# A two-layer hybrid decoder step on one core: the zero fills of two DRAM scratch tensors, moved from GpSimd's queue to ScalarE's and written from a smaller source

## The chip, the cores and the metric

The kernel runs on one core of a Trainium2 chip. The metric is the device time of one execution in microseconds (us), the median over several runs. An execution can also be recorded by the hardware profiler; all rows below come from one such recording.

## The reference

One inference step over 256 new prompt tokens and 8 sample tokens (264 columns in all, width 1024), in float32. Each sub-layer has an RMS norm before it and a residual add behind it.

- Layer 0: an HGRN2 gated linear recurrence (projection `x @ w_in` to 4 x 1024, recurrence over 8 heads with a 128 x 128 state each, output projection), then a dense SwiGLU, `(silu(x @ w1) * (x @ w3)) @ w2`, with an inner width of 3584.
- Layer 1: a gated convolution of width 3 (input projection to 3 x 1024, output projection), then an expert SwiGLU: a router picks 2 of 8 experts for each token, each expert being a SwiGLU of the same inner width 3584, and the two results are added with softmax weights.
- At the end a final norm. Outputs are the tokens and the new recurrence and convolution states.

## The kernel before

The kernel is written by hand for each engine, with semaphores between them; each engine runs its own list of instructions in order. An engine that issues a DMA does so as one instruction of that list.

**Weights.** SyncE loads every weight matrix in chunks of 2 MB into `raw`, which has three slots (`chunk`, L313). A chunk of a w1, w3 or projection matrix is made of pieces of 2 KB in each row, 1024 of them. Each chunk is then split in two *pieces* (of 128 x 2048 numbers). ScalarE copies a piece to a rounded high part `whi` (L510 in `hi`, L683 in `hi_rel`), and VectorE subtracts it from the raw numbers to get the low part `wlo` (L878). TensorE multiplies high by high, high by low and low by high (L1556 to L1558), so each matrix product is made of three. Before the expert layer `whi` and `wlo` have three buffers. A slot of `raw` is loaded again when `wlo` of both its pieces is done; ScalarE starts on a piece when its buffer is free, which TensorE signals with `used`. `split_to(n)` on an engine's list emits the split instructions of all pieces before n that aren't emitted yet.

**Around the change.** The output projection of the recurrence ends layer 0's mixer. After it ScalarE makes the squares of the new residual, TensorE sums them, and ScalarE takes the root (`root("ffn0")`, L538). By then pieces up to number 21 are split. The dense SwiGLU starts with `P0 = 2 * C_FFN = 20`: pieces 20 and 21 are the first block of w1, pieces 22 and 23 the first of w3. TensorE's order is piece 20, the sum of squares in between, pieces 21, 22, 23, and then the later blocks, seven in all. On ScalarE the lines behind `root("ffn0")` are:

```python
            root("ffn0")
            P0 = 2 * C_FFN
...
            split_to(P0 + 4)
            ffn_silu(0)
            split_to(P0 + 6)
            ffn_high(0, None)
```

**The scratch tensors.** The expert layer gathers tokens by expert. `xg_rows` and `y_rows` are tensors in DRAM with 8 x 384 rows of 1024 numbers (12.6 MB each): each expert has 384 slots. GpSimd scatters each token's row to two slots of `xg_rows` (L481); one block of 128 slots at a time is then loaded, run through the expert's weights, and stored to `y_rows` (L848), and at the end each token's two rows are gathered back (L492). A first block of 128 slots is always run for each expert; further blocks only if an expert has more than 128 tokens. The fills write zeros to all slots first.

**The fills before.** GpSimd waits for the end of the layer-0 output split (`xl_out`), clears `zeros`, a tile of 128 x 2048 numbers that lies in memory which the convolution uses later, and issues twelve DMAs of 2 MB in turn to `xg_rows` and `y_rows`, each one waited for before the next (L471). Each contiguous piece of the source is 8 KB. VectorE waits for all of them before it writes `ue`, at the convolution's start (L1284), and GpSimd waits for them before the scatter.

Of the kernel before, what the change touches and what calls it, by code (L numbers as in the profile page):

```python
# [18 lines left out]
F32 = mybir.dt.float32  # L19
# [4 lines left out]
P = 128  # L24
# [8 lines left out]
def build(nc, x_prompt, x_sample, state_hgrn, state_conv, norm_mix, norm_ffn, norm_final,  # L33
# [3 lines left out]
    D = x_prompt.shape[2]  # L37
    TP = x_prompt.shape[1]
    B = x_sample.shape[0]
    T = TP + B  # L40
# [8 lines left out]
    FB = FF // FW  # L49
    E = moe_router.shape[2]  # L50
# [12 lines left out]
    SLOTS = 3 * P  # L63
# [7 lines left out]
    with ExitStack() as ctx:  # L71
        top = [(nc.sbuf_base + 63) // 64 * 64]

        def at(name, shape, dt, offset):
            return nc.alloc_sbuf_tensor_at(name, shape, dt, offset=offset)

        def size(shape, dt):
            n = 2 if dt == BF16 else 4
            for s in shape[1:]:
                n *= s  # L80
            return (n + 31) // 32 * 32

        def keep(name, shape, dt=F32):
            t = at(name, shape, dt, top[0])
            top[0] += size(shape, dt)
            return t
# [16 lines left out]
        before_bf = keep("before_bf", [P, P], BF16)  # L103
        ones_bf = keep("ones_bf", [P, P], BF16)
        iota = keep("iota", [P, P])
        VN = {"mix0": 0, "mix1": 8, "ffn0": 16, "ffn1": 24, "final": 32, "lb0": 40, "lb1": 48,
              "lb2": 56, "gn": 64, "cw0": 72, "cw1": 80, "cw2": 88}
        NV = 96
# [9 lines left out]
        R0 = top[0]  # L118
        assert R0 + 88000 < nc.sbuf_usable_end, (R0, nc.sbuf_usable_end)

        def region(offset, *specs):
            out = []
            for name, shape, dt in specs:
                out.append(at(name, shape, dt, offset))
                offset += size(shape, dt)
                assert offset <= nc.sbuf_usable_end, (name, offset)
            return out, offset
# [22 lines left out]
        def st_of(h):  # L150
# [10 lines left out]
        (fh, fl, fs, fx, fh_last, fl_last), _ = region(  # L161
            R0, ("fh", [P, 4, T], F32R), ("fl", [P, 4, T], F32R), ("fs", [P, 4, T], F32),
            ("fx", [P, 4, T], F32), ("fh_last", [P, 4, T], F32R), ("fl_last", [P, 4, T], F32R))
        (zeros,), o = region(R0 + 6 * size([P, 4, T], F32), ("zeros", [P, 2 * D], F32))
        assert o <= Z1
        UE = 2 + TP + 3 * B
        (zc, ue, yc, cg, cgr), o = region(
            R0, ("zc", [P, 2 * DT, T], F32), ("ue", [P, DT, UE], F32),
# [24 lines left out]
                                          ("back2", [P, TT, D], F32), ("yrows", [P, TT, D], F32))  # L193
        xg_rows = nc.dram_tensor("xg_rows", (E * SLOTS, D), F32).ap()
        y_rows = nc.dram_tensor("y_rows", (E * SLOTS, D), F32).ap()

        FILL = E * SLOTS // (FB - 1)
        assert FILL * (FB - 1) == E * SLOTS and FILL % (2 * P) == 0

        def bufs(q):  # L200

# [8 lines left out]
        def sem(name):  # L210
            if name not in sems:
                sems[name] = ctx.enter_context(nc.semaphore(name))
            return sems[name]
# [12 lines left out]
        for n in uses:  # L226
            if "@" in n:
                n, group = n[:-2], int(n[-1])
# [197 lines left out]
        @block.gpsimd  # L426
        def _(pool):
            g = nc.gpsimd
            made = sem("pool_made")
            g.memset(ident[:, :], 0.0).then_inc(made, 1)  # L430
            g.memset(ones[:, :], 1.0).then_inc(made, 1)
            g.memset(causal[:, :], 1.0).then_inc(made, 1)
            g.memset(before[:, :], 1.0).then_inc(made, 1)
            g.memset(eps[:, :], EPS).then_inc(made, 1)
            g.iota(iota[:, :], [[1, P]], base=0, channel_multiplier=0,
                   allow_small_or_imprecise_dtypes=True).then_inc(made, 1)
            pool.wait_ge(made, 6)
            g.affine_select(out=ident[:, :], in_=ident[:, :], compare_op=ALU.not_equal, fill=1.0,
                            base=0, pattern=[[-1, P]], channel_multiplier=1).then_inc(made, 1)

            c3 = causal[:, :].rearrange("p (c t) -> p c t", t=CH)
            g.affine_select(out=causal[:, :], in_=causal[:, :], compare_op=ALU.is_ge, fill=0.0,
                            base=0, pattern=[[1, P]], channel_multiplier=-1).then_inc(made, 1)
            g.affine_select(out=before[:, :], in_=before[:, :], compare_op=ALU.is_gt, fill=0.0,
                            base=0, pattern=[[1, P]], channel_multiplier=-1).then_inc(made, 1)
            pool.wait_ge(made, 9)
            g.affine_select(out=c3, in_=c3, compare_op=ALU.is_ge, fill=0.0,
                            base=0, pattern=[[-CH, CPB], [0, CH]], channel_multiplier=1
                            ).then_inc(sem("consts"), 1)

            g.memset(pb[:, :, :], 0.0).then_inc(sem("pb_cleared"), 1)
            pool.wait_ge(sem("banded"), 1)
            pool.wait_ge(sem("kv_low"), 2)
            pool.wait_ge(sem("turned1"), 1)
            for u in range(2 * DT):
                h, j = u // 2, u % 2
                if u >= 2:
                    pool.wait_ge(sem("outer_mm"), u - 1)
                g.tensor_tensor(vbd[:, j, :, :],
                                vs[:, h, :].bitcast(F32).unsqueeze(1).to_broadcast([BR, 4, P]),  # L460
                                band[:, 4 * j:4 * j + 4].unsqueeze(2).to_broadcast([BR, 4, P]),
                                ALU.mult).then_inc(sem("vbd_ready"), 1)


            pool.wait_ge(sem("xh_out"), 2)
            pool.wait_ge(sem("xl_out"), 2)
            g.memset(zeros[:, :], 0.0).then_inc(sem("zeros_made"), 1)
            pool.wait_ge(sem("zeros_made"), 1)
            for i in range(FB - 1):
                for n, dst in enumerate((xg_rows, y_rows)):  # L470
                    g.dma_start(dst[FILL * i:FILL * (i + 1), :].rearrange("(p r s) n -> p r (s n)", p=P, s=2),  # L471
                                zeros[:, :].unsqueeze(1).to_broadcast([P, FILL // P // 2, 2 * D])
                                ).then_inc(sem("zero_filled"), 16)
                    pool.wait_ge(sem("zero_filled"), 16 * (2 * i + n + 1))

            pool.wait_ge(sem("zero_filled"), 32 * (FB - 1))
            pool.wait_ge(sem("idx_ready"), 1)
            for t in range(TT):
                pool.wait_ge(sem("xs_ready"), t + 1)
                for choice in range(2):  # L480
                    g.indirect_dma_start(  # L481
                        out=xg_rows[:, :],
                        out_offset=bass.IndirectOffsetOnAxis(ap=idx[0:rows[t], choice, t:t + 1], axis=0),
                        in_=xs[0:rows[t], t, :], in_offset=None).then_inc(sem("dispatched"), 16)
            pool.wait_ge(sem("dispatched"), 2 * TT * 16)
            g.dma_start(xg[:, :], xg_rows[0:P, :]).then_inc(sem("first_rows_loaded"), 16)


            pool.wait_ge(sem("all_stored"), 1)
            for t in range(TT):  # L490
                for choice, dst in ((0, back1), (1, back2)):
                    g.indirect_dma_start(  # L492
                        out=dst[0:rows[t], t, :], out_offset=None, in_=y_rows[:, :],
                        in_offset=bass.IndirectOffsetOnAxis(ap=idx[0:rows[t], choice, t:t + 1], axis=0)
                        ).then_inc(sem(f"returned{t}"), 16)
# [3 lines left out]
        def _(act):  # L499
# [36 lines left out]
            def root(which):  # L536
                act.wait_ge(sem("ss_done_" + which), 1)
                a.activation(rs[:, :], ss_bank(which)[:, 0:T], ACT.Sqrt, bias=eps[:, :],  # L538
                             scale=1.0 / D).then_inc(sem("rs_" + which), 1)
# [84 lines left out]
            for c in range(8):  # L624
# [3 lines left out]
                n = 4 * IN_ORDER[c]  # L628
# [29 lines left out]
            for j in range(2):  # L658
# [2 lines left out]
                high_half("ffn0", j)  # L661
                squares("ffn0", j)
            root("ffn0")

            P0 = 2 * C_FFN

# [97 lines left out]
            for j in range(2):  # L764
                act.wait_ge(sem("xt_turned"), j + 1)
                for t in range(TT):
                    r = rows[t]
# [87 lines left out]
            for t in range(TT):  # L855
                r = rows[t]
# [9 lines left out]
        def _(dve):  # L866
# [25 lines left out]
            def vec(name, d):  # L892
                return vecs[:, VN[name] + d:VN[name] + d + 1]

# [42 lines left out]

            l = [vecs[:, VN[f"lb{i}"]:VN[f"lb{i}"] + DT] for i in range(3)]
            then(v.tensor_tensor(lbs[:, 3, :], l[0], l[1], ALU.max))
# [151 lines left out]
            def low_out(j):  # L1091
# [5 lines left out]
            then(v.tensor_tensor(router[:, :, :], router[:, :, :],  # L1097
                                 vecs[:, VN["ffn1"]:VN["ffn1"] + DT].unsqueeze(2).to_broadcast([P, DT, E]),
                                 ALU.mult))
            dve.sem_inc(sem("router_scaled"), 1)  # L1100
            for i in range(3):
                n = slice(32 * i, 32 * i + 32)
# [177 lines left out]

            S0 = 2 + TP
            ues = ue[:, :, S0:UE].rearrange("p d (b r) -> p d b r", r=3)
            dve.wait_ge(sem("zero_filled"), 32 * (FB - 1))
            v.memset(ue[:, :, 0:2], 0.0).then_inc(sem("ue_ready"), 1)  # L1284
            v.tensor_copy(ues[:, :, :, 0:2], bufT[:, :, :, :]).then_inc(sem("ue_ready"), 1)
            zb, zcc = zc[:, 0:DT, :], zc[:, DT:2 * DT, :]
            n = UE - 2
            for c in range(6):
                p = 2 * (C_CIN + c)
# [214 lines left out]
            for t in range(TT):  # L1504
                r = rows[t]
# [8 lines left out]
            for t in range(TT):  # L1514
                r = rows[t]
# [448 lines left out]
```

## Time and profile before

| what | value |
|---|---|
| median of 3 runs | 1670.2 us (1669.38 to 1672.1) |
| the profiled execution's own time | 1669.38 us |
| its span, first to last instruction | 1667.6 us |
| TensorE busy | 1547.7 us (93%) |
| VectorE busy | 1255.2 us (75%) |
| ScalarE busy | 924.9 us (55%) |
| GpSimd busy | 46.8 us (3%) |
| mean granted TensorE clock | 0.951 |

The profile divides the execution in stages: recurrence up to about 262 us, the dense SwiGLU from there to about 517 us, convolution and routing to about 668 us, and then the eight experts. A busy share is not yet a limit: what counts in each stage is which wait ends last there. PE in a row is TensorE's matmul side, DVE is VectorE, ACT is ScalarE, POOL is GpSimd and SP is SyncE; an engine name with a q is its queue of instructions that aren't counted as busy. An arrow `<-` behind a time names what ended the idle time.

### The profile page before, as it was taken

What the parts mean: (1) busy time and instruction counts of PE and PEld (TensorE: products, weight loads), DVE (VectorE), ACT (ScalarE), POOL (GpSimd) and SP (SyncE); (2) the same over time, 40 slices, a digit from 0 to 9 for tenths busy, and PEclk for the clock granted to TensorE, in tenths of its full rate; (3) what the DMA queues carried; (4) which work ended last, traced back from release to release, by engine and by line L of the source; (5) the groups of instructions that cost most, each with busy time, mean ns of one, the idle gap of its engine ahead of it and who ended that gap; (6) DMA issues with size and microseconds to landing.
All of it is one profiled execution on the core that took longest, in us unless ns stands there. A gap on an engine that the chain in (4) does not pass through costs nothing.

```text
span 1667.6 us, 22483 instructions
## 1 busy us (share of the span) xinstructions
PE 1547.7 (93%) x8718; PEld 1353.4 (81%) x8719; DVE 1255.2 (75%) x936; ACT 924.9 (55%) x645; POOL 46.8 (3%) x57
## 2 busy tenths in 40 slices
PE   6987889999997992999999999999999999999992
PEld 6987779999997991788888778888888888878882
DVE  5994467565566754788888888888888888888883
ACT  4411124334333333677767667777777677667761
POOL 0002010000000002000000000000000000000001
PEclk9996669999998996999999999999999999999997
DMA  7525138897452644799999999999999999999972
GB/s 249 184 101 170 45 102 328 337 373 272 163 190 104 212 155 178 276 353 386 362 366 366 369 361 374 380 367 377 371 387 382 358 383 371 369 376 373 376 295 92
DMA packets 209768, 484.98 MB, mean 291 GB/s; under 512 B 5514, under 2 KB 23018, under 8 KB 206652
## 3 DMA queue, kind: packets, MB, share of 16 engines
q1 hardware_dynamic: 202504, 448.49, 73.8%
q0 software_dynamic: 4688, 30.02, 4.5%
q10 hardware_dynamic: 2532, 5.84, 1.0%
q8 instruction: 32, 0.52, 0.1%
q14 instruction: 12, 0.10, 0.0%
HBM read 446.97 MB, written 37.40 MB: 290 GB/s over the span
## 4 chain that ended last, share of the span: by engine, by line
PE 63%; DMA 13%; DVE 12%; issue 6%; ACT 4%; POOL 1%; ACTq 0%; DVEq 0%; SPq 0%; POOLq 0%
DMA raw<-in_moe_w 12%; PE Q L1895 12%; PE Q L1851 8%; PE Q L1853 8%; PE Q L1852 8%; PE Q L1556 8%; PE Q L1557 7%; PE Q L1558 7%; DVE wlo L878 5%; ACT whi L747 3%; PE Q L1669 1%; PE Q L1880 1%; DVE pb L1076 1%; PE Q L1642 1%; DVE pb L989 1%
## 5 line engine op out<-in xcount | busy, mean ns | idle before, releaser
L878 DVE TENSOR_TENSOR wlo<-raw,whi 128x2048 fp32r<-128x2048 f32 x414 | 941.0, 2289 | 228.8 <-ACT whi L747 140.9
L747 ACT ACTIVATE whi<-raw 128x2048 fp32r<-128x2048 f32 x336 | 635.4, 1916 | 266.1 <-DMA raw<-in_moe_w 225.8
L1851 PE MATMUL Q<-whi,xgh 128*128 128x512 f32 x896 | 359.0, 401 | 3.0 <-DVE xgl L1450 2.8
L1853 PE MATMUL Q<-whi,xgl 128*128 128x512 f32 x896 | 354.0, 395 | 0.0
L1852 PE MATMUL Q<-wlo,xgh 128*128 128x512 f32 x896 | 352.8, 394 | 0.0
L1556 PE MATMUL Q<-xh,whi 128*128 128x264 f32 x1024 | 298.6, 292 | 20.5 <-DVEq L1045 8.0
L1557 PE MATMUL Q<-xl,whi 128*128 128x264 f32 x1024 | 296.9, 290 | 0.0
L1558 PE MATMUL Q<-xh,wlo 128*128 128x264 f32 x1024 | 295.5, 289 | 0.0
L1556 PEld LDWEIGHTS Q<-xh,whi 128*128 128x128 f32 x1024 | 198.7, 194 | 22.4 <-issue 11.9
L1851 PEld LDWEIGHTS Q<-whi,xgh 128*128 128x128 f32 x896 | 169.6, 189 | 39.9 <-DVE xgl L1450 2.8
L1853 PEld LDWEIGHTS Q<-whi,xgl 128*128 128x128 f32 x896 | 169.3, 189 | 38.4
L1852 PEld LDWEIGHTS Q<-wlo,xgh 128*128 128x128 f32 x896 | 169.7, 189 | 36.2
L1557 PEld LDWEIGHTS Q<-xl,whi 128*128 128x128 f32 x1024 | 198.7, 194 | 0.1
L1558 PEld LDWEIGHTS Q<-xh,wlo 128*128 128x128 f32 x1024 | 198.2, 194 | 0.0
L1895 PE MATMUL Q<-whi,hth 128*128 128x512 f32 x448 | 177.5, 396 | 3.4 <-DVE htl L1474 3.3
L1895 PE MATMUL Q<-whi,htl 128*128 128x512 f32 x448 | 176.7, 394 | 0.0
L1895 PE MATMUL Q<-wlo,hth 128*128 128x512 f32 x448 | 176.0, 393 | 0.0
L683 ACT ACTIVATE whi<-raw 128x2048 fp32r<-128x2048 f32 x36 | 68.8, 1910 | 90.2 <-PE Q L1558 90.2
L510 ACT ACTIVATE whi<-raw 128x2048 fp32r<-128x2048 f32 x42 | 79.3, 1907 | 67.5 <-PE Q L1558 64.5
L1895 PEld LDWEIGHTS Q<-whi,hth 128*128 128x128 f32 x448 | 84.5, 189 | 24.9 <-issue 3.0
L1895 PEld LDWEIGHTS Q<-whi,htl 128*128 128x128 f32 x448 | 84.4, 188 | 18.9
L1895 PEld LDWEIGHTS Q<-wlo,hth 128*128 128x128 f32 x448 | 84.3, 188 | 18.5
(228 smaller groups left out, 1163.2 us busy)
## 6 DMA issues: line engine op xcount, KB each, us to landing
raw<-in_moe_w SPq DMA_DIRECT2D x168, 2048.0 KB, 10.0
raw<-in_ffn_w SPq DMA_DIRECT2D x21, 2048.0 KB, 10.5
raw<-in_hgrn_w_in SPq DMA_DIRECT2D x8, 2048.0 KB, 8.2
xg_rows<-zeros POOLq DMA_DIRECT2D x6, 2048.0 KB, 10.7
y_rows<-zeros POOLq DMA_DIRECT2D x6, 2048.0 KB, 12.0
raw<-in_conv_w_in SPq DMA_DIRECT2D x6, 2048.0 KB, 8.4
raw<-in_hgrn_w_out SPq DMA_DIRECT2D x2, 2048.0 KB, 8.4
st<-in_state_hgrn SPq DMA_DIRECT2D x8, 512.0 KB, 5.5
```

What stands on the lines that cost most here:

```text
L510: a.activation(whi[:, buf, :], raw[:, slot, PW * half:PW * (half + 1)], ACT.Copy).then_inc(hi_done, 1)
L683: a.activation(whi[:, base % SPLIT, :], raw[:, n % RAW, PW * (base % 2):PW * (base % 2 + 1)], ACT.Copy).then_inc(hi_done, 1)
L747: a.activation(bufs(q)[0], raw[:, n % RAW, PW * (q % 2):PW * (q % 2 + 1)], ACT.Copy).then_inc(hi_done, 1)
L878: v.tensor_tensor(low, raw[:, slot, PW * half:PW * (half + 1)], high.bitcast(F32), ALU.subtract).then_inc(lo_done, 1)
L989: then(v.reciprocal(pb[:, hs_, :], pa[:, hs_, :]))
L1556: t_.matmul(out, w[wslice], xhi, start=start, stop=False, **kw)
L1557: t_.matmul(out, w[wslice], xlo, start=False, stop=False, **kw)
L1558: return t_.matmul(out, lo[wslice], xhi, start=False, stop=stop, **kw)
L1851: t_.matmul(out, xgh[:, kt, :], high[:, w], start=(kt == 0), stop=False)
L1852: t_.matmul(out, xgh[:, kt, :], low[:, w], start=False, stop=False)
L1853: mm = t_.matmul(out, xgl[:, kt, :], high[:, w], start=False, stop=(kt == DT - 1))
L1895: mm = t_.matmul(out, lhs[:, f, :], rhs[:, w], start=(begin and f == 0 and lhs is hth and rhs is high), stop=(last and f == 3 and lhs is h ...
```

## The change

The twelve fills on GpSimd's queue go, with their memset, their waits and the tile `zeros`. A new tile `zrow` of 128 x 256 numbers, in memory of its own, is cleared by GpSimd at the program's start. ScalarE issues nine DMAs from it right behind `root("ffn0")`: one for all of `xg_rows`, and one for each expert's second and third block of `y_rows`. The first block of `y_rows`, which a store always covers, is not filled any more. Each contiguous piece of the source is now 1 KB, repeated over the destination. VectorE's wait at the convolution's start is gone, and GpSimd's wait before the scatter counts the nine.

```diff
@@ keep
+        zrow = keep("zrow", [P, D // 4])
@@ region
-        (zeros,), o = region(R0 + 6 * size([P, 4, T], F32), ("zeros", [P, 2 * D], F32))
@@ gpsimd, constants
             g.memset(eps[:, :], EPS).then_inc(made, 1)
+            g.memset(zrow[:, :], 0.0).then_inc(sem("zrow_made"), 1)
@@ gpsimd, behind the samples' outer products
-            pool.wait_ge(sem("xh_out"), 2)
-            pool.wait_ge(sem("xl_out"), 2)
-            g.memset(zeros[:, :], 0.0).then_inc(sem("zeros_made"), 1)
-            pool.wait_ge(sem("zeros_made"), 1)
-            for i in range(FB - 1):
-                for n, dst in enumerate((xg_rows, y_rows)):
-                    g.dma_start(dst[FILL * i:FILL * (i + 1), :].rearrange("(p r s) n -> p r (s n)", p=P, s=2),
-                                zeros[:, :].unsqueeze(1).to_broadcast([P, FILL // P // 2, 2 * D])
-                                ).then_inc(sem("zero_filled"), 16)
-                    pool.wait_ge(sem("zero_filled"), 16 * (2 * i + n + 1))
-
-            pool.wait_ge(sem("zero_filled"), 32 * (FB - 1))
+            pool.wait_ge(sem("zero_filled"), 16 * (E + 1))
             pool.wait_ge(sem("idx_ready"), 1)
@@ scalar, behind root("ffn0")
+            act.wait_ge(sem("zrow_made"), 1)
+            act.dma_start(xg_rows.rearrange("(p r) (q n) -> p (r q) n", p=P, q=4),
+                          zrow[:, :].unsqueeze(1).to_broadcast([P, E * SLOTS // P * 4, D // 4])
+                          ).then_inc(sem("zero_filled"), 16)
+            for e in range(E):
+                act.dma_start(y_rows[e * SLOTS + P:(e + 1) * SLOTS, :].rearrange(
+                    "(p r) (q n) -> p (r q) n", p=P, q=4),
+                    zrow[:, :].unsqueeze(1).to_broadcast([P, (SLOTS - P) // P * 4, D // 4])
+                    ).then_inc(sem("zero_filled"), 16)
@@ vector, before the convolution
-            dve.wait_ge(sem("zero_filled"), 32 * (FB - 1))
             v.memset(ue[:, :, 0:2], 0.0).then_inc(sem("ue_ready"), 1)
```

## Rows read from the trace of the kernel before

**Rows 1.** The page's slices of the span, each 41.7 us.
```profile
PE   6987889999997992999999999999999999999992
...
PEclk9996669999998996999999999999999999999997
```

**Rows 2.** The dense feed-forward's stretches; the first row names the columns.
```profile
core 0: us, PE busy (x) PEld busy (x) DVE busy (x) ACT busy (x) POOL busy (x), PEclk, DMA share, GB/s
282.00:340.00 58.00, 58.00 (x480) 58.00 (x479) 34.91 (x20) 22.95 (x14) 3.04 (x6) 1.00 0.89 334
...
375.00:410.00 35.00, 35.00 (x290) 35.00 (x289) 20.85 (x12) 13.34 (x8) 0.00 (x0) 1.00 0.71 264
```

**Rows 3.** Waits of ScalarE, 282 to 503 us: releaser, total us, times, longest.
```profile
ACT whi L683 <- PE Q L1558: 84.0, 22, 9.8
ACT fs L670 <- DVE fs L1212: 35.0, 7, 5.3
```

**Rows 4.** The fills by their tile: ns min/median/max, first and last start; landing.
```profile
L471 POOL DMA_DIRECT2D y_rows<-zeros x6: 679/688/715, 258.2 to 373.0; - x6
L467 POOL MEMSET zeros<- x1: 1811/1811/1811, 247.7 to 247.7; 128x2048 f32 x1
...
DMA to landing us min/median/max: 7.8/11.9/12.9
```

**Rows 5.** VectorE in order of time, at the convolution's start: start, us, line.
```profile
537.05 0.07 DVE L1284 MEMSET ue<- 128x16 f32 x1
```

**Rows 6.** GpSimd in order of time, then TensorE: the program's start.
```profile
2.74 0.31 POOL L447 TENSOR_SCALAR_AFFINE_SELECT causal<-causal 128x128 f32<-128x128 f32 x1
...
6.49 1.68 PE L1533 MATMUL Q<-ident,xrows 128*128 128x128 f32 x6 [6.49 <-DMA xrows<-in_x_sample]
```

**Rows 7.** ScalarE in order of time, where the change puts its transfers.
```profile
274.59 0.48 ACT L538 ACTIVATE rs<-Q,eps 128x264 f32<-128x264 f32 x1 [2.18 <-PE Q L1549]
274.97 3.70 ACT L510 ACTIVATE whi<-raw 128x2048 fp32r<-128x2048 f32 x2
```

**Rows 8.** SyncE's issues of line 313: ns min/median/max, starts; the third apart.
```profile
L313 SPq DMA_DIRECT2D raw<-in_hgrn_w_in x2: 578/676/775, 4.8 to 5.5; - x2
...
L313 SPq DMA_DIRECT2D raw<-in_hgrn_w_in x1: 3638/3638/3638, 6.3 to 6.3; - x1
...
L313 SPq DMA_DIRECT2D raw<-in_moe_w x168: 367/373/387, 588.4 to 1610.7; - x168
```

**Rows 9.** SyncE's issues at 124 us: a chunk, then two heads' states.
```profile
L313 SPq DMA_DIRECT2D raw<-in_ffn_w x1: 368/368/368, 124.4 to 124.4; - x1
...
L348 SPq DMA_DIRECT2D st<-in_state_hgrn x2: 582/2142/3701, 124.8 to 125.4; - x2
```

**Rows 10.** DMA of 6.3 to 9.94 us, then of 124.4 to 129.1 us: packets, MB, share.
```profile
q1 hardware_dynamic: 480, 0.97, 96.3%
...
q1 hardware_dynamic: 566, 1.16, 72.3%
```

**Rows 11.** DMA of 126 to 131 us, then of 154.5 to 157 us: the same columns.
```profile
q1 hardware_dynamic: 910, 1.86, 98.3%
...
q1 hardware_dynamic: 982, 0.49, 65.4%
```

**Rows 12.** VectorE in order of time, behind rows 7's weight pieces.
```profile
277.05 4.50 DVE L878 TENSOR_TENSOR wlo<-raw,whi 128x2048 fp32r<-128x2048 f32 x2
281.95 1.26 DVE L1212 TENSOR_TENSOR fs<-Q,rstd 128x1056 f32<-128x1056 f32 x1 [0.41 <-PE Q L1558]
```

**Rows 13.** TensorE after an idle stretch, in time, then by windows as rows 2.
```profile
668.60 0.79 PE L1851 MATMUL Q<-whi,xgh 128*128 128x512 f32 x1 [2.42 <-DVE xgl L1450]
673.88 0.51 PE L1851 MATMUL Q<-whi,xgh 128*128 128x512 f32 x1
...
669.00:673.80 4.80, 4.80 (x12) 0.50 0.18 34
676.00:680.00 4.00, 4.00 (x19) 1.00 0.71 268
```

More of the change, by code:

```diff
@@ L163, in build @@
             ("fx", [P, 4, T], F32), ("fh_last", [P, 4, T], F32R), ("fl_last", [P, 4, T], F32R))
-        (zeros,), o = region(R0 + 6 * size([P, 4, T], F32), ("zeros", [P, 2 * D], F32))
-        assert o <= Z1
         UE = 2 + TP + 3 * B
@@ L195, in build @@
         y_rows = nc.dram_tensor("y_rows", (E * SLOTS, D), F32).ap()
-        FILL = E * SLOTS // (FB - 1)
-        assert FILL * (FB - 1) == E * SLOTS and FILL % (2 * P) == 0
         def bufs(q):
```

## The prediction

> **What bounds the kernel now.** I read the page's slices first. TensorE is busy for eight or nine tenths of most slices, and it falls back only around the recurrence, at the norms and at the routing [rows 1]. The fills lie in the dense SwiGLU, so that stage decides. There the windows show TensorE busy for all of 58 of 58 us and all of 35 of 35 us, at full granted clock, both while the fills ran beside the weight loads (DMA share 0.89) and after they had mostly gone (0.71) [rows 2]. A block of the stage costs the same 35 us in either. The waits of ScalarE say why: what it waits for is TensorE's release of a buffer, 22 times and 84.0 us in all, or VectorE's scaled product, and never a weight load [rows 3]. So in this stage TensorE sets the pace, ScalarE has slack of a few us at a time (9.8 us at the most), and DMA has slack too. A change to the fills can't win anything here by making DMA traffic lighter; it can lose, if it holds ScalarE for longer than that slack, since no weight piece reaches TensorE except through ScalarE.
>
> **The change part by part.**
>
> *Removed on GpSimd.* The 1.81 us memset and twelve issues go; the last one started at 373.0 us, and a fill took 12.9 us to land at most [rows 4]. VectorE's removed wait stood ahead of a memset at 537.05 us [rows 5], 151 us after the last fill was in (373.0 + 12.9 = 386). It waited for nothing: 0 us gained. GpSimd's scatter comes later still.
>
> *Added on GpSimd.* The memset of `zrow`, an eighth as wide as `zeros`, stands ahead of the constants' last step. That step ends at 2.74 + 0.31 = 3.05 us, and TensorE's first matmul starts at 6.49 us, released by an input load [rows 6]. There are 3.4 us of cover, and even the whole 1.81 us of the wide memset fits in them: 0 us.
>
> *Less traffic.* 12.6 + 8.4 = 21.0 MB are written in place of 25.2 MB. By the first part that is worth 0 us.
>
> *Nine DMAs on ScalarE's list.* This is the part that costs. ScalarE reaches them when the root ends, at 274.59 + 0.48 = 275.07 us; behind them in its list stand the copies of pieces 22 and 23, which before started at 274.97 us, straight behind the root [rows 7]. How long is ScalarE held?
>
> The count first. The source's contiguous piece is 1 KB, so `xg_rows` is 3072 x 4 = 12,288 packets and `y_rows` is 8 x 256 x 4 = 8192, together 20,480. Before, with 8 KB pieces, it was 25.2 MB / 8 KB = 3072.
>
> Then the price of an issue. On an empty queue one costs nearly nothing: the 168 expert chunks of 1024 packets each took 0.37 us at the median [rows 8]. But when three come in a row, the third is held. At the program's start the issues took 0.58, 0.78 and then 3.64 us [rows 8]; at 124 us a chunk and two heads' states, 1024 packets each, took 0.37, 0.58 and 3.70 us [rows 9]. In the first case 480 packets had gone through by the end of the third issue, in the second 566 [rows 10], out of 3072 handed over. So the issuing engine was let go when about 3072 - 480 = 2592 or 3072 - 566 = 2506 packets were still outstanding, though the bytes behind them were very different (2 KB packets in the one, mostly 512 B ones in the other). I read this as a queue that takes about 2550 packets, and an issuing engine that stands until its last packet fits. These rows are of SyncE's queue; I take ScalarE's to be alike. It must then stand until 20,480 - 2550 = 17,930 packets have drained.
>
> The Trainium skill has a rule that speaks the same way and against this change: in Perfetto Trace Analysis, "DMA Instruction — HWDGE (DVE, Sync)", the profiled time of such an instruction on its issuing sequencer ends only once all its descriptors have been generated, and only then is the sequencer free for the next one. By that rule the nine would be nine long issues; by the median row alone they would be 9 x 0.37 = 3.3 us.
>
> Then the price of a packet. No row has 1 KB packets alone. 2 KB ones: 910 packets took 98.3% of 16 engines for 5 us, 86.4 ns each. 512 B ones, which here are stores to DRAM as the fills are: 982 packets took 65.4% of 16 engines for 2.5 us, 26.6 ns each [rows 11]. These bound it from both sides. On the line between them 1 KB costs 26.6 + 59.8 / 3 = 46.5 ns. With the engines 98.3% busy, as in the 2 KB row where the queue was full, the hold is 17,930 x 46.5 / 16 / 0.983 = 53.0 us. With 26.6 ns it would be 30.3 us, with 86.4 ns 98.5 us. The weight loads don't lengthen it much: they are stopped too, since a slot of `raw` is loaded again only when its pieces are split.
>
> By the Trainium skill (Advanced Engine Details and Errata, "Clock Domains") an unobstructed 1 KiB descriptor takes 42 to 43 ns; with 42.5 ns the same estimate would be 48.4 us.
>
> What is late next. ScalarE is free at 275.1 + 53.0 = 328.1 us. Piece 22 then needs its high copy, and behind that its low one: before, from the start of the copies at 274.97 to the end of the first of two subtractions at 277.05 + 4.50 / 2 = 279.30 us it was 4.3 us [rows 7, 12]. TensorE starts piece 22 at 332.4 us. Before, it went from piece 21 to 22 without a gap; piece 21's product was done at 281.9 us (VectorE's scaling at 281.95 us was released by it) [rows 12]. TensorE still has piece 21 to work on in the new kernel, since that one is split before the root. It stands for 332.4 - 281.9 = 50.5 us.
>
> After an idle stretch TensorE comes back slow. At the first expert it ran from 668.60 to 673.88 us at a granted clock of 0.50, one matmul each 0.40 us (12 in 4.8), and then at 1.00 one each 0.21 us (19 in 4.0) [rows 13]: 1.2 GHz and then 2.4 GHz. 5.3 us at the slow pace lose 5.3 x (1 - 0.21 / 0.40) = 2.5 us.
>
> Nothing gives this back: behind piece 22 the stage is TensorE's again, with no idle time in it to be used up [rows 2]. The last 2550 packets drain in 7.5 us behind ScalarE's release, beside the split of pieces that are long loaded: 0 us.
>
> **Sum.** 50.5 + 2.5 = 53.0 us, on the profiled execution's own 1669.4 us (its span 1667.6 and 1.8 around it): 1722.4 us. The profiled execution is 0.8 us below the median of the three runs, so it is as good a base as that.
>
> **The rivals.**
>
> *ScalarE isn't held.* The queue takes the nine as it takes lone chunks, and the data move on their own. For it: all later issues took 0.37 us [rows 8]; against it: in none of those was there a backlog, and both times there was one, the issue was held. Price: ScalarE is free at 275.1 + 3.3 = 278.4, piece 22 is ready at 282.7, 0.8 us after piece 21's end: 1670.2 us. It decides if the hold is under 281.9 - 275.1 - 4.3 = 2.5 us. The Trainium skill has a rule for this side too (DMA: Bandwidth & Descriptors, "Issuing engines are not separate DMA queues"): what an issue costs the sequencer is usually small beside the DMA itself. The median row agrees with it, the two backlog rows do not.
>
> *Held, but less.* A large transfer counts in the queue otherwise than small ones do, so that only `xg_rows` holds ScalarE, and the eight of `y_rows` fit. Then (12,288 - 2550) x 46.5 / 16 / 0.983 = 28.8 us, and 28.8 + 275.1 + 4.3 - 281.9 + 2.5 = 28.8: 1698.2 us. Nothing in the rows asks for it.
>
> *1 KB packets cost as 2 KB ones.* 98.5 us of hold, 45.5 more: 1768 us. DRAM writes in small pieces could do that; the 512 B stores at 26.6 ns speak against it [rows 11].
>
> *Faster.* Weight loads land earlier with the fills gone from beside them, and the stage gets shorter. For it: they shared the DMA engines (share 0.89). Against it: no load ends a wait in the stage [rows 3]; below 1669 us only if ScalarE isn't held as well.
>
> **How the numbers follow.** Held as worked out: 0.84, and it alone gives 1705 to 1745 us with the packet's price and the backlog uncertain. Not held: 0.07. Held less: 0.03. Dearer packets: 0.05. Faster: 0.01. A difference of 0.2% (3.3 us) is about what a measurement of this kernel tells from no change. Slower: 0.84 + 0.03 + 0.05 = 0.92, same 0.07, faster 0.01. The prediction is 1722 us. For the range I leave out the case without a hold below and the dear packets above, and stretch the likeliest one's own range a little above for packet costs between the bounds: 1704 to 1750.
>
> **What would show it.** On ScalarE's queue, one issue to `xg_rows` of about 29 us at 275 us, and eight to `y_rows` of 1024 packets x 46.5 / 16 / 0.983 = 3.0 us each. TensorE idle from 282 to about 332 us, its wait ended by `wlo` of line 878, and its clock at 0.50 for some 5 us behind that. About 20,600 more packets on queue q10. The dense stage's later blocks still 35 us, everything later shifted by the same amount. I am wrong if ScalarE's issues are short; if they are long but the 1 KB packet's price is off, only the size is.

## The result, and the profile after

The changed kernel is slower by 3.1%: the median is 1724.0 us (4 runs, 1717.0 to 1728.4) against 1671.2 us for the kernel before on the same chip (4 runs), ratio 1.0312 with a 95% interval of 1.0271 to 1.0353. Its profiled execution took 1722.5 us.

The page of the changed kernel: span, the engines' totals, TensorE's slices (43.0 us each) with the granted clock, and the queue that the fills are on now.

```profile
span 1720.6 us, 22477 instructions
...
PE 1549.7 (90%) x8718; PEld 1355.2 (79%) x8719; DVE 1254.7 (73%) x936; ACT 925.5 (54%) x645; POOL 36.7 (2%) x45
...
PE   6987895299999899299999999999999999999993
...
PEclk9986677599999899599999999999999999999997
...
q10 hardware_dynamic: 23156, 26.81, 4.6%
```

Against [rows 1] one thing stands out: the slices that begin at 258 and 301 us, with TensorE at five tenths and at two where it was at nine. TensorE's total is nearly the old one (1549.7 us against 1547.7): its work is the same, and it stood. The 20,480 packets of the fills (one for each contiguous piece of 1 KB) are now on q10, ScalarE's queue, where 2532 packets were before.

ScalarE in order of time answers to [rows 7]; "ACTq" rows are DMA issues on its queue.

```profile
275.12 0.48 ACT L524 ACTIVATE rs<-Q,eps 128x264 f32<-128x264 f32 x1 [2.34 <-PE Q L1545]
275.13 0.67 ACTq L652 DMA_DIRECT2D xg_rows<-zrow  x1
275.83 54.12 ACTq L656 DMA_DIRECT2D y_rows<-zrow  x8
330.06 3.71 ACT L496 ACTIVATE whi<-raw 128x2048 fp32r<-128x2048 f32 x2 [54.46 <-issue]
```

The root still starts at 275.1 us. Then come 0.67 us for `xg_rows` and 54.12 us for the eight of `y_rows`. The copies of pieces 22 and 23, which before followed the root at once, begin at 330.06 us; of the 54.46 us before them ScalarE's compute side waited for nothing but its own list ("issue"). The eight issues to `y_rows` together, the memset of `zrow`, and the first of the eight apart: durations min/median/max in ns.

```profile
L656 ACTq DMA_DIRECT2D y_rows<-zrow x8: 2925/2986/32663, 275.8 to 327.0; - x8
L431 POOL MEMSET zrow<- x1: 311/311/311, 1.4 to 1.4; 128x256 f32 x1
...
L656 ACTq DMA_DIRECT2D y_rows<-zrow x1: 32663/32663/32663, 275.8 to 275.8; - x1
```

The long one of 32,663 ns is the first of the eight, at 275.8 us; the other seven took 2.9 to 3.4 us each. So the big transfer did not hold ScalarE, the small one behind it did.

VectorE's subtraction follows, then TensorE's wait ends (start and duration of the two subtractions; then TensorE's wait from 262 to 503 us, total, times, longest).

```profile
332.08 4.49 DVE L875 TENSOR_TENSOR wlo<-raw,whi 128x2048 fp32r<-128x2048 f32 x2 [54.53 <-ACT whi L496]
```

```profile
PE Q L1552 <- issue: 52.2, 1, 52.2
```

TensorE's first matmul behind that wait:

```profile
334.47 0.56 PE L1552 MATMUL Q<-xh,whi 128*128 128x264 f32 x1 [52.17 <-issue]
```

The profile names no releaser for it ("issue"). By the times it is the low part of piece 22: the first of the two subtractions ended at about 332.08 + 4.49 / 2 = 334.3 us, 0.2 us before TensorE started.

The stretches of TensorE, as in [rows 2] and [rows 13]:

```profile
core 0: us, PE busy (x), PEclk, DMA share, GB/s
282.00:330.00 48.00, 0.30 (x3) 0.53 1.04 346
334.40:339.40 5.00, 4.93 (x22) 0.50 0.89 257
350.00:385.00 35.00, 35.00 (x290) 1.00 0.47 171
385.00:420.00 35.00, 35.00 (x290) 1.00 0.51 180
```

TensorE stood 52.2 us, came back at a granted clock of 0.50 (1.2 GHz) for 5.0 us, and from there on the blocks are those of [rows 2]: busy for 35 of 35 us with 290 recorded matmuls, at full clock. The DMA share in those blocks is 0.47 and 0.51 where it was 0.71 and more, and it bought nothing.

### The profile page after: what moved, and what is told of

It reads as the page before. It is cut to its first block, busy times and chain, and to the rows that moved or that the text cites. A ratio compares the mean times of both kernels' runs of the same rounds, so it can differ in the third digit from the quotient of the medians.

```text
span 1720.6 us, 22477 instructions
## 1 busy us (share of the span) xinstructions
PE 1549.7 (90%) x8718; PEld 1355.2 (79%) x8719; DVE 1254.7 (73%) x936; ACT 925.5 (54%) x645; POOL 36.7 (2%) x45
## 3 DMA queue, kind: packets, MB, share of 16 engines
q10 hardware_dynamic: 23156, 26.81, 4.6%
## 4 chain that ended last, share of the span: by engine, by line
PE 73%; DVE 10%; issue 7%; DMA 6%; ACT 3%; POOL 1%; ACTq 0%; DVEq 0%; POOLq 0%; SPq 0%
PE Q L1891 15%; PE Q L1849 10%; PE Q L1847 10%; PE Q L1848 10%; PE Q L1552 7%; PE Q L1553 7%; PE Q L1554 7%; DMA raw<-in_moe_w 5%; DVE wlo L875 3%; PE Q L1876 1%; PE Q L1665 1%; ACT whi L744 1%; DVE pb L986 1%; DVE pb L1073 1%; PE Q L1638 1%
## 6 DMA issues: line engine op xcount, KB each, us to landing
xg_rows<-zrow ACTq DMA_DIRECT2D x1, 12288.0 KB, 38.4
```

## The experiments

Two readings of what holds ScalarE are put against each other. "Own last packet fits" is the one that the prediction used: an issue ends when all but a fixed number of the packets handed over so far, its own included, have drained (the prediction takes 2550, the expectations 2400). "One ahead" is the one that the row of 32,663 ns suggests: an issue ends when all but some 1400 of the packets handed over *before* it have drained, whatever its own size. These outstanding packets ahead are called the room below.

Each ratio is to the kernel before, run beside the experiment on the same chip (1669.0 us over 13 runs for the first four experiments, 1668.2 us over 23 for the other four), with its 95% interval.

**The order turned round.** The same nine transfers, the big one last.

```diff
             act.wait_ge(sem("zrow_made"), 1)
-            act.dma_start(xg_rows..., zrow...)
             for e in range(E):
                 act.dma_start(y_rows[e * SLOTS + P:(e + 1) * SLOTS, :]..., zrow...)
+            act.dma_start(xg_rows..., zrow...)
```

> The same nine transfers, but the eight to y_rows (1024 packets each) go first and the one to xg_rows (12,288) last. 'Own last packet fits' (the theory of the prediction: an issue ends when all but about 2400 of the packets handed over so far have drained): the sum is unchanged, so ScalarE is held about 55 us and the time stays at about 1724 us. 'One ahead' (an issue ends once everything ahead of it has left its own descriptor stage, with some 1400 packets of room, whatever its own size): the last issue waits for 8192 - 1400 packets at 47.5 ns / 16, about 20 us, and the big transfer then runs on its own; about 1689 us.

Measured: 1686.5 us, ratio 1.0116 (1.0093 to 1.014). ScalarE's issues, in order of time:

```profile
274.77 18.79 ACTq L653 DMA_DIRECT2D y_rows<-zrow  x8
293.59 2.81 ACTq L657 DMA_DIRECT2D xg_rows<-zrow  x1
296.51 3.71 ACT L496 ACTIVATE whi<-raw 128x2048 fp32r<-128x2048 f32 x2 [21.26 <-issue]
```

ScalarE is held 21.6 us in place of 55, with the same packets, bytes, count of issues, engine and place. The big transfer's issue took 2.81 us and landed 63.6 us later on its own. DMA packets up to the end of that issue (274.7 to 296.4 us; the 96 small ones are completions):

```profile
DMA packets 6858, 6.94 MB, mean 320 GB/s; under 512 B 96, under 2 KB 6857, under 8 KB 6857
...
q10 hardware_dynamic: 6857, 6.92, 96.9%
```

8192 - (6857 - 96) = 1431 packets of the transfers *ahead* of it were outstanding when its issue ended, and its own 12,288 did not count. "Own last packet fits", which asked for 55 us and 1724 us, falls; "one ahead" forecast 20 us and 1689 us.

**The big fill alone.** From the kernel before.

```diff
@@ gpsimd, constants
+            g.memset(zrow[:, :], 0.0).then_inc(sem("zeros_made"), 1)
...
@@ scalar, behind root("ffn0")
+            act.wait_ge(sem("zeros_made"), 1)
+            act.dma_start(xg_rows.rearrange("(p r) (q n) -> p (r q) n", p=P, q=4),
+                          zrow[:, :].unsqueeze(1).to_broadcast([P, E * SLOTS // P * 4, D // 4])
+                          ).then_inc(sem("xg_filled"), 16)
...
@@ gpsimd, the fills
-                for n, dst in enumerate((xg_rows, y_rows)):
+                for n, dst in enumerate((y_rows,)):
...
```

VectorE then waits for the six fills of `y_rows`, and GpSimd's scatter for the one of `xg_rows`.

> From the kernel before: only the fill of xg_rows goes to ScalarE as one transfer of 12,288 packets of 1 KB; y_rows stays with GpSimd in six fills of 8 KB packets. 'Own last packet fits': the single issue holds ScalarE for (12,288 - 2400) x 47.5 ns / 16 = 29 us or more (GpSimd's fills share the engines), about 1700 us. 'One ahead': the issue takes under 1 us because nothing is ahead of it, and the time is that of the kernel before, 1671 us within 3 us.

Measured: 1666.8 us, ratio 0.9981 (0.9964 to 0.9998): no loss. (The interval lies just under 1; why it should be 0.2% faster is open.) The issue of 12,288 packets is the first row, and the copies stand right behind it:

```profile
275.03 0.69 ACTq L668 DMA_DIRECT2D xg_rows<-zrow  x1
275.83 3.72 ACT L512 ACTIVATE whi<-raw 128x2048 fp32r<-128x2048 f32 x2 [0.33 <-issue]
```

**Larger source pieces.** The nine with pieces of 8 KB and of 4 KB; `zrow` then lies where `zeros` did, is cleared at the same place, and VectorE waits for the fills again.

```diff
@@ with 8 KB
...
-            act.dma_start(xg_rows.rearrange("(p r) (q n) -> p (r q) n", p=P, q=4),
-                          zrow[:, :].unsqueeze(1).to_broadcast([P, E * SLOTS // P * 4, D // 4])
+            act.dma_start(xg_rows.rearrange("(p r s) n -> p r (s n)", p=P, s=2),
+                          zrow[:, :].unsqueeze(1).to_broadcast([P, E * SLOTS // P // 2, 2 * D])
...
@@ with 4 KB
...
+            act.dma_start(xg_rows.rearrange("(p r) n -> p r n", p=P),
+                          zrow[:, :].unsqueeze(1).to_broadcast([P, E * SLOTS // P, D])
...
```

The issues to `y_rows` are changed in the same way.

> The nine transfers on ScalarE with a source piece of 8 KB: 1536 + 8 x 128 = 2560 packets for the same 21 MB. 'The hold goes by bytes' (rival): 43 us or more of hold, about 1712 us. 'Own last packet fits': 2560 - 2400 packets at 306 ns / 16, 3 us plus the issues, about 1675 us. 'One ahead': the last issue waits until 2432 - 1400 packets have drained, about 20 us, about 1690 us.

> The nine transfers on ScalarE with a source piece of 4 KB: 3072 + 8 x 256 = 5120 packets. By bytes: about 44 us of hold, 1713 us. 'Own last packet fits': (5120 - 2400) x 158 ns / 16 = 27 us, about 1697 us. 'One ahead': (4864 - 1400) x 158 / 16 = 34 us, about 1704 us.

Measured: 1703.1 us with 8 KB, ratio 1.0196 (1.0174 to 1.0217); 1705.1 us with 4 KB, ratio 1.0214 (1.0197 to 1.0231). ScalarE's issues with 8 KB, and the packets on its queue up to the end of the second issue (279.0 to 288.96 us):

```profile
278.82 0.69 ACTq L655 DMA_DIRECT2D xg_rows<-zrow  x1
279.55 29.31 ACTq L659 DMA_DIRECT2D y_rows<-zrow  x8
308.97 3.71 ACT L499 ACTIVATE whi<-raw 128x2048 fp32r<-128x2048 f32 x2 [29.67 <-issue]
```

```profile
q10 hardware_dynamic: 451, 3.69, 89.5%
```

The same with 4 KB (275.0 to 295.83 us):

```profile
274.74 0.68 ACTq L655 DMA_DIRECT2D xg_rows<-zrow  x1
275.45 38.41 ACTq L659 DMA_DIRECT2D y_rows<-zrow  x8
313.97 3.71 ACT L499 ACTIVATE whi<-raw 128x2048 fp32r<-128x2048 f32 x2 [38.76 <-issue]
```

```profile
q10 hardware_dynamic: 1968, 8.06, 96.6%
```

The holds are 30.0 and 39.1 us, against 54.8 with 1 KB. Both are longer than I expected of "one ahead" (20 and 34 us), because I had taken the 1400 packets of room from the 1 KB case. Here 1536 - 451 = 1085 and 3072 - 1968 = 1104 packets of the transfer ahead were outstanding when the second issue ended. With a room of 1085 the last issue of the 8 KB kernel waits for 2432 - 1085 packets; at the 316 ns that a packet takes by that row (89.5% of 16 engines for 9.96 us over 451) this is 27 us. With 4 KB it is 4864 - 1104 packets at 164 ns (96.6% of 16 engines for 20.83 us over 1968), 38 us against the 39.1. What the 8 KB case is over is in one issue, the seventh of the eight:

```profile
L659 ACTq DMA_DIRECT2D y_rows<-zrow x1: 6110/6110/6110, 300.3 to 300.3; - x1
```

At the end of the last issue 2432 - 1475 = 957 packets ahead were outstanding there, not 1085; why that issue was long is open. Neither the byte reading (43 us, 44 us) nor "own last packet fits" (3 us, 27 us) comes near both. The room is no number of transfers either: the 957 packets are seven and a half of the small transfers of 128 packets, while in the changed kernel's last issue about 1390 packets were outstanding ahead, less than one and a half of those of 1024. The profiled execution of the 8 KB kernel reached the fills at 278.8 us, 3.7 us later than that of the changed kernel, before any of them was issued (so did those of the spread and the SyncE kernel below, at 279.0 and at 278.9 us for the root), so some of its time isn't the hold's.

**All of `y_rows` in one.** Two big transfers back to back; the second writes the first blocks too, and GpSimd's wait counts two.

```diff
-            for e in range(E):
-                act.dma_start(y_rows[e * SLOTS + P:(e + 1) * SLOTS, :]..., zrow...)
+            act.dma_start(y_rows.rearrange("(p r) (q n) -> p (r q) n", p=P, q=4),
+                          zrow[:, :].unsqueeze(1).to_broadcast([P, E * SLOTS // P * 4, D // 4])
+                          ).then_inc(sem("zero_filled"), 16)
```

> The fill of y_rows as one transfer of all its 12,288 packets (its first blocks too, so 24,576 packets in all in place of 20,480), right behind that of xg_rows. 'Own last packet fits': the hold grows with the packets to (24,576 - 2400) x 47.5 ns / 16 = 66 us, about 1735 us. 'One ahead': the second issue waits only for xg_rows, (12,288 - 1400) x 47.5 / 16 = 32 us, and the rest runs on its own: ScalarE held about 34 us, 1669 + 34 - 2.5 + 2.2 = about 1703 us, though more is written.

Measured: 1705.5 us, ratio 1.021 (1.0188 to 1.0231).

```profile
274.47 0.68 ACTq L652 DMA_DIRECT2D xg_rows<-zrow  x1
275.18 32.68 ACTq L655 DMA_DIRECT2D y_rows<-zrow  x1
307.96 3.71 ACT L496 ACTIVATE whi<-raw 128x2048 fp32r<-128x2048 f32 x2 [33.02 <-issue]
```

The second issue took 32.68 us, the same as that of the 1024-packet transfer in its place (32.66): what it waits for is what lies ahead, not itself. 20% more packets are written in all, and by the ratios the kernel is about 17 us faster than the changed one.

**The same two, 210 us apart.** The second leaves its place behind the first and goes to the last but one block of the feed-forward.

```diff
             def ffn_block(i, last):
...
                 hi_rel(b0 + 5, i)
                 if last:
+                    act.dma_start(y_rows.rearrange("(p r) (q n) -> p (r q) n", p=P, q=4),
+                        zrow[:, :].unsqueeze(1).to_broadcast([P, E * SLOTS // P * 4, D // 4])
+                        ).then_inc(sem("zero_filled"), 16)
```

> The same two transfers of 12,288 packets, one behind the root and one some 210 us later, in the feed-forward's block before the last. 'One ahead': the first has long been generated when the second is issued, both issues take under 1 us: the time of the kernel before, 1669 us within 4. If issues of such a size hold ScalarE in themselves: two holds of 29 us, over 1720 us. The rival that the packets cost time beside the weight loads: they run beside them here as well and would show as longer feed-forward blocks than 35 us.

Measured: 1668.7 us, ratio 0.9999 (0.9984 to 1.0014). The issues by their tile (ns, start), and two stretches of the feed-forward, columns as in [rows 2]:

```profile
L652 ACTq DMA_DIRECT2D xg_rows<-zrow x1: 674/674/674, 274.2 to 274.2; - x1
L692 ACTq DMA_DIRECT2D y_rows<-zrow x1: 558/558/558, 486.0 to 486.0; - x1
```

```profile
282.00:317.00 35.00, 35.00 (x291) 35.00 (x290) 20.02 (x12) 14.89 (x10) 0.00 (x0) 1.00 1.05 380
340.00:375.00 35.00, 35.00 (x290) 35.00 (x289) 20.85 (x12) 13.34 (x8) 0.00 (x0) 1.00 0.50 180
```

25 MB in 1 KB packets on ScalarE's queue cost nothing, even in a stretch where they fill the DMA engines beside the weight loads (share 1.05): TensorE is busy throughout there too.

**The nine, spread out.**

```diff
-            act.dma_start(xg_rows..., zrow...)
-            for e in range(E):
+            for e in range(2):
                 act.dma_start(y_rows[e * SLOTS + P:(e + 1) * SLOTS, :]..., zrow...)
             def ffn_block(i, last):
...
                 hi_rel(b0 + 5, i)
+                act.dma_start(y_rows[bass.ds(i * SLOTS + 2 * SLOTS + P, SLOTS - P), :]..., zrow...)
                 if last:
+                    act.dma_start(xg_rows..., zrow...)
```

> The nine transfers of the changed kernel, all still on ScalarE and with 1 KB packets: two of y_rows behind the root, one in each of six feed-forward blocks, and xg_rows behind the last of them. 'One ahead': never more than 1400 packets ahead of an issue, so none is held over 1 us: the time of the kernel before within 4 us. 'Packets and engine cost it' (rival: 1 KB packets or ScalarE's queue are bad in themselves): clearly above 1680 us.

Measured: 1668.7 us, ratio 1.0 (0.9987 to 1.0013). None of the nine issues took over 0.70 us:

```profile
L693 ACTq DMA_DIRECT2D y_rows<-zrow x6: 548/549/577, 314.5 to 489.7; - x6
...
L653 ACTq DMA_DIRECT2D y_rows<-zrow x2: 677/678/679, 279.0 to 279.7; - x2
...
L698 ACTq DMA_DIRECT2D xg_rows<-zrow x1: 699/699/699, 490.3 to 490.3; - x1
```

So the whole loss of the change is that the nine stand in a row.

**On SyncE's list.**

```diff
             chunk(C_FFN + 1, kp(ffn_w3[0])[:, :, 0:FW])
+            sp.wait_ge(sem("zrow_made"), 1)
+            sp.dma_start(xg_rows..., zrow...)
+            for e in range(E):
+                sp.dma_start(y_rows[e * SLOTS + P:(e + 1) * SLOTS, :]..., zrow...)
```

> The nine transfers on SyncE's list, behind the load of the first w3 chunk (at about 238 us), ScalarE has none. If the hold is of whoever issues: SyncE stands about 55 us, until 293 us, the next chunk load goes out then instead of at 253 us and lands behind some 2400 packets at about 307 us; ScalarE's copy of its piece comes 20 us late and the time is about 1690 us, ScalarE's wait being ended by a weight load. If ScalarE's queue were special: no hold, 1669 us.

Measured: 1696.2 us, ratio 1.016 (1.0134 to 1.0186). SyncE's queue in order of time, and the wait of ScalarE that it makes (total, times, longest):

```profile
242.10 0.68 SPq L359 DMA_DIRECT2D xg_rows<-zrow  x1
242.83 58.47 SPq L363 DMA_DIRECT2D y_rows<-zrow  x8
301.68 22.56 SPq L309 DMA_DIRECT2D raw<-in_ffn_w  x4
```

```profile
ACT whi L505 <- DMA raw<-in_ffn_w: 29.1, 1, 29.1
```

SyncE is held 59.2 us (242.10 to 301.30), a little longer than ScalarE was, with a weight chunk ahead of the nine and on the same queue; about 1320 packets ahead were outstanding at the end of its long issue. I had expected 1690 us: the nine went out 4 us later and were held 4 us longer than I took them to be. The chunk that went out at 252.7 us in the kernel before now goes at 301.68, and ScalarE waits 29.1 us for it. The hold falls on whoever issues, and the price is what that engine's list feeds.

## Where the prediction was right and where it was not, point by point

The prediction was 1722 us (1704 to 1750), and 1724.0 us were measured. The path is as forecast: ScalarE is held, piece 22 is split late, TensorE stands. What was wrong is how the hold is counted, and that this did not show in the time is luck: the last of the nine has the size of the transfers that the rule was read from.

- *TensorE sets the pace, lighter DMA traffic wins nothing*: shown. TensorE is busy for 35 of 35 us with 290 or 291 recorded matmuls at a DMA share of 0.47, 0.50 or 1.05.
- *The removed wait, the memset of `zrow`*: no cost was seen. The memset took 0.31 us, the root started at 275.1 us against 274.6.
- *20,480 packets*: q10 has 23,156, which is 2532 + 20,480 and 16 completions for each of the nine.
- *The price of a packet*, 46.5 ns over 0.983, so 47.3 ns: from 276.5 to 308.49 us the trace has (packets, MB, share of 16 engines)

```profile
q10 hardware_dynamic: 10873, 11.13, 104.3%
```

which is 32.0 us x 16 / 10,873 = 47.1 ns. The two factors were both off and made up for each other: the packets took 104.3% of 16 engines (they overlap) in place of 98.3%, and 47.1 x 1.043 = 49.1 ns each in place of 46.5. The line between the 512 B and the 2 KB rows [rows 11] came out 5% low. The Trainium skill's 42 to 43 ns (Advanced Engine Details and Errata, "Clock Domains") is for an unobstructed descriptor; in this stream of writes no such price was seen.
- *"A queue that takes about 2550 packets, and an issuing engine that stands until its last packet fits"*: this step was wrong in its mechanism. An issue ends when what is *ahead* of it has drained to about 1400 packets (1 KB) or 1100 (4 and 8 KB); its own packets don't count. In the changed kernel the eight issues to `y_rows` ended with 1373 to 1496 packets ahead outstanding, counted on q10 up to each one's end. In both rows that I read it from, the third transfer had 1024 packets itself [rows 8 to 10], and 1400 + 1024 is close to the 2550 that I inferred: the two readings can't be told apart there. They part when sizes differ, and so my rows of the profile to come were wrong: I expected an issue of 29 us to `xg_rows` and eight of 3 us, and it was one of 0.67, one of 32.7 and seven of 3. The last transfer of the nine is by luck again one of 1024 packets, so both readings give the same hold: 20,480 - 2550 = 17,930 packets, or 19,456 - 1400 = 18,056. The turned-round order is the case in which mine would have been off by 33 us. The Trainium skill's rule (Perfetto Trace Analysis, "DMA Instruction — HWDGE (DVE, Sync)"), by which an issue lasts until its own descriptors have been generated, has the direction of the loss right. The rows don't agree with it: the issue of 12,288 packets took 0.67 us and that of 1024 behind it 32.66 us, so the length goes by the transfer ahead. The Trainium skill's other rule (DMA: Bandwidth & Descriptors, "Issuing engines are not separate DMA queues"), that an issue costs the sequencer little beside the DMA itself, fits the spread kernel and not the nine in a row.
- *The hold of 53.0 us*: 54.8 (275.13 to 329.95 us).
- *TensorE stands 50.5 us*: 52.2, with its wait put down to "issue" and not to `wlo`, as said above. The 4.3 us from ScalarE's release to TensorE's start were 4.4 (330.06 to 334.47 us).
- *2.5 us for the clock*: 5.0 us at 0.50, with a matmul of 264 columns each 0.22 us in place of 0.12, so 2.2 us lost.
- *Sum*: 52.2 + 2.2 = 54.4 and half a us for the later root. The stage behind starts 54.8 us late (ScalarE issues the load of `gffn` at 589.4 us against 534.6). The span grew by 53.0: what comes behind took 1.8 us less, which is inside what executions of one kernel differ by (1669.4 to 1673.1 us for the kernel before), and which brings the profiled execution's 1722.5 us closer to the 1722.4 of the sum than its steps deserve.
- *The rivals*: "not held" is what the spread and the two-apart kernels do; "held, but less" had the wrong one of the two, as the big transfer was issued in 0.67 us and the small ones behind it held ScalarE; dearer packets are excluded by the 47.1 ns.

## What to carry to other kernels

An engine that issues DMAs in a row can be held until nearly all of what it handed over has drained, and everything behind in its list is held with it; count the packets *ahead* of each issue, not the bytes and not the issue's own. Put large background transfers last in a row, or one at a time between other work, and on a list that nothing urgent follows (no run here tried such a list for the nine in a row). A backlog's price can be read from a trace that hardly has one, but two cases with equal sizes can't tell what it is counted in.

## What the runs showed of the hardware that I had not expected

- One issue of 12,288 packets took 0.56 to 0.70 us whenever nothing, or a single weight chunk, was ahead of it, and the transfer then ran by itself: landed after 38.4 us alone ahead of the others, and after 91 us beside GpSimd's fills and the weight loads.
- The room ahead of an issue was 1407 and 1431 packets of 1 KB, 1104 of 4 KB and 1085 of 8 KB, each at the end of the issue behind the big transfer or of the big one behind the small. It is no exact number: in the turned-round order the small issues that were held ended with 1070 to 1544 packets ahead. 1024 packets plus what drains in about one us (340, 98 and 51 of them) would fit these four; that is only an estimate from them.
